# One block per row pair: packing the second token half's gemm blocks and depthwise convolution at the front of the expert rows

**Profile.** The page is one execution under the profiler, slowest core; times in us unless marked ns, Lnnn a source line. Parts: engine busy times, 40 slices in busy tenths (PEclk is TensorE's granted clock), DMA queues, the critical chain, the costliest instruction groups (busy, mean ns, idle before and its releaser), DMA issues.

```text
span 2817.4 us, 24016 instructions
## 1 busy us (share of the span) xinstructions
PE 2459.5 (87%) x7738; PEld 1387.5 (49%) x7738; DVE 1611.6 (57%) x3512; ACT 703.2 (25%) x1985; POOL 605.5 (21%) x612
## 2 busy tenths in 40 slices
PE   4998696778999999898989998799989887777776
PEld 2442395753444454486866664365444442333232
DVE  4740674442555610183347878776666666677664
ACT  2112021222001000111233333333433332333232
POOL 1100000000000000000123334443444444444441
PEclk7998597699999989999999999999999999999999
DMA  6541000202444412153489999999999999999996
GB/s 252 179 164 45 0 0 0 60 32 66 162 145 154 164 65 72 43 151 103 157 363 401 418 419 420 418 413 417 420 416 420 419 416 422 411 421 422 415 415 258
DMA packets 124244, 714.27 MB, mean 254 GB/s; under 512 B 13406, under 2 KB 17502, under 8 KB 58348
## 3 DMA queue, kind: packets, MB, share of 16 engines
q0 software_dynamic: 87552, 587.24, 51.3%
q1 hardware_dynamic: 36588, 125.75, 13.0%
HBM read 710.84 MB, written 2.10 MB: 253 GB/s over the span
## 4 chain that ended last, share of the span: by engine, by line
PE 52%; DMA 21%; DVE 6%; ACT 3%; issue 1%; POOL 0%; DVEq 0%; ACTq 0%; POOLq 0%
PE PS L483 52%; DMA arena<-experts_dram,ecur 21%; DVE arena L1855 2%; DVE arena L1312 1%; ACT arena L1227 1%; ACT L1223 0%; DMA ring<-query_dram 0%; ACT const L1231 0%; DVE arena L1562 0%; ACT const L1229 0%; DVE xT L1312 0%; PE PS L696 0%; ACT arena L1223 0%; DVE arena L1318 0%; DVE hT L1312 0%
## 5 line engine op out<-in xcount | busy, mean ns | idle before, releaser
L483 PE MATMUL PS<-arena,const 128*128 128x512 f32 (+2 forms) x2140 | 979.9, 607 | 199.3 <-ACT const L1231 167.6
L483 PE MATMUL PS<-hT,ring 128*128 128x256 f32 (+1 forms) x2880 | 874.8, 462 | 24.0 <-ACT hT L971 14.6
L1855 DVE CUSTOM_DVE_ANT_0 arena<-arena 128x1024 f32<-128x1024 f32 x512 | 626.7, 1224 | 364.7 <-DMA arena<-experts_dram,ecur 361.3
L1966 POOL DMA_INDIRECT arena<-experts_dram,ecur x512 | 554.5, 1083 | 1244.1 <-PE PS L483 798.2
L483 PEld LDWEIGHTS PS<-arena,const 128*128 128x128 f32 x2140 | 404.9, 197 | 714.3 <-issue 442.9
L483 PEld LDWEIGHTS PS<-hT,ring 128*128 128x128 f32 x2880 | 548.5, 191 | 355.0 <-issue 304.2
L483 PE MATMUL PS<-arena,ring 128*128 128x512 f32 (+2 forms) x736 | 270.1, 534 | 12.3 <-DVE arena L1318 7.9
L1223 ACT ACTIVATE arena<-arena 128x2 f32<-128x2 f32 x256 | 51.9, 203 | 714.1 <-DVE arena L1855 713.7
L483 PEld LDWEIGHTS PS<-arena,ring 128*128 128x128 f32 x736 | 146.7, 220 | 135.5 <-issue 126.8
L483 PE MATMUL PS<-arena 128*128 128x128 f32 (+2 forms) x1216 | 181.9, 314 | 23.3 <-DVE arena L1312 8.7
L483 PEld LDWEIGHTS PS<-arena 128*128 128x128 f32 x1216 | 166.2, 215 | 42.2 <-issue 17.3
(11 more groups left out here) (204 smaller groups left out, 1427.4 us busy)
## 6 DMA issues: line engine op xcount, KB each, us to landing
arena<-ada_dram POOLq DMA_DIRECT2D x96, 512.0 KB, 5.1
ring<-w_in_dram SPq DMA_DIRECT2D x80, 512.0 KB, 6.5
ring<-up_dram SPq DMA_DIRECT2D x44, 512.0 KB, 3.6
ring<-query_dram SPq DMA_DIRECT2D x32, 512.0 KB
ring<-w_out_dram SPq DMA_DIRECT2D x24, 512.0 KB, 3.6
ring<-down_dram SPq DMA_DIRECT2D x16, 704.0 KB, 4.0
ring<-branch_dram SPq DMA_DIRECT2D x16, 512.0 KB
arena<-experts_dram,ecur POOLq DMA_INDIRECT x512
```

Source lines behind the costliest of these rows:

```text
L483: return nc.tensor.matmul(o, l, r, start=start, stop=stop)
L1855: V.tensor_tensor_reduce(out=u, in0=u, in1=hrow[:, (r // HEADS) % 2, :], scale=1.0, scalar=0.0, op0=MUL, op1=ADD, accum_out=dots[:, p % NB ...
L1966: nc.gpsimd.indirect_dma_start(out=ring_e[:, g % RING, :], out_offset=None, in_=a["experts"], in_offset=bass.IndirectOffsetOnAxis(ap=ecur[ ...
```

**Timings so far.**

- median of 3 runs: 2821.16 us (2820.5 to 2821.98)
- the profiled execution: 2819.05 us, span 2817.4 us
- TensorE busy: 2459.5 us (87%)
- VectorE busy: 1611.6 us (57%)
- ScalarE busy: 703.2 us (25%)
- expert row loads: 512, from 1413.6 us on
- DMA over the span: 714.27 MB, mean 254 GB/s

**Reference program.**

```python
def second_block(x, c, ...):
    h = rmsnorm_2(x, norm1_g[l]) * (1.0 + scale1) + shift1
    proj = h @ w_in[l] + b_in[l]                  # 28 blocks of 128 columns
    p, a, g = proj[..., :512], proj[..., 512:1536], proj[..., 1536:]
    y_pool = pool_branch(p, pool_w[l], pool_scale[l], pool_up[l])
    y_conv = conformer_branch(a, dw_kernel[l], dw_bias[l], conv_ln_g[l], conv_ln_b[l], conv_out[l])  # depthwise, 31 taps
    merged = jax.nn.sigmoid(g[..., :D_MODEL]) * y_pool + jax.nn.sigmoid(g[..., D_MODEL:]) * y_conv
    x = x + gate1 * (merged @ w_out[l])
    h2 = rmsnorm_2(x, norm2_g[l]) * (1.0 + scale2) + shift2
    x = x + gate2 * peer(h2, w_query[l], sub_keys_1[l], sub_keys_2[l], expert_u[l], expert_v[l])
    return rmsnorm_2(x, final_g)

def chunk_fn(hc):                                 # in peer: 128 tokens
    q = (hc @ w_query).reshape(PEER_CHUNK, PEER_HEADS, PEER_KEY_DIM)
    ...                                           # 16 of 16,384 experts for each token and each of 8 heads
    u = jnp.take(expert_u, experts, axis=0)
    act = jax.nn.gelu(jnp.einsum('chkd,cd->chk', u, hc))
    v = jnp.take(expert_v, experts, axis=0)
    return jnp.einsum('chk,chkd->cd', gate * act, v)
```

**Change tried.** It changes only the lists of pair numbers. The 28 input blocks went to pairs 6 to 46 at two blocks in three pairs and now go to pairs 8 to 35, one each. The 124 taps of the depthwise convolution went three a pair from pair 18 and now go six a pair from pair 17. The layer norm moves from pair 61 to 40. The branch blocks went to pairs 70 to 80 and now go to 49 to 56; the output blocks from 84 to 94 to 60 to 67, one each; the norm behind them from 97 to 70. The first four queries of the second half move from pairs 102 to 108 to 75 to 81; the other twelve stay. The order in which weights stream follows the same lists.

```diff
-WIN_AT = [6 + 3 * m // 2 for m in range(28)]
-POOL_AT = [16 + 3 * g for g in range(4)]
-DW_AT = [18 + i // 3 for i in range(4 * TAPS)]
-LN_AT = 61
-BRANCH_AT = [70 + 3 * m // 2 for m in range(KT)]
-WOUT_AT = [84 + 3 * m // 2 for m in range(KT)]
-NORM_AT = 97
+WIN_AT = [8 + m for m in range(28)]
+POOL_AT = [17 + 3 * g for g in range(4)]
+DW_AT = [17 + i // 6 for i in range(4 * TAPS)]
+LN_AT = 40
+BRANCH_AT = [49 + m for m in range(KT)]
+WOUT_AT = [60 + m for m in range(KT)]
+NORM_AT = 70
 QUERY_AT = [{m: 2 * (m - EARLY) + 1 for m in range(EARLY, 16)},
-            {m: 102 + 2 * m if m < 4 else 112 + 4 * (m - 4) for m in range(16)}]
+            {m: 75 + 2 * m if m < 4 else 112 + 4 * (m - 4) for m in range(16)}]
```

**Predicted.** The prediction took TensorE and the DMA engines as both full where the change acts. 29 us lost on 44 pairs, less 18 us softened by the ring, leaves 11; taps add about 6: +17 us, 2838 us, range 2821 to 2864.

**After the run.** Run time went up by 0.59%.

| | before | after |
|---|---|---|
| median | 2820.83 us (2819.52 to 2821.98) | 2838.22 us (2834.38 to 2839.25) |
| the profiled execution's span | 2817.4 us | 2836.7 us |

The ratio is 1.0059, 95% interval 1.0042 to 1.0077: 17 us slower.

What follows compares the result with a forecast made beforehand.

Steps and rivals of the forecast that it cites:

- The old spacing was balanced: Input blocks at two in three pairs: TensorE and DMA both full; a whole block a pair loses 0.67 us of DMA time.
- What the pairs behind it save gives nothing more back: Pairs after the packed blocks: DMA-bound at 5.04 us, so the 29 us lost on 44 pairs is not recovered there.
- the ring of nine rows: Start of each packed phase: rows in flight soften the loss, 8 us for input blocks, 5 us per 8-block phase, 18 together.
- the term of about nothing: Packed branch and output phases, 8 blocks each: 0.67 us lost a pair, less 5 us softened in each phase.
- Six taps a pair add about 6 us: Packed taps: VectorE needs 6.3 us a pair, close under 6.96; uneven pairs and two tap pairs behind the last block add 6 us.
- The other side: Whole kernel: front's excess fully absorbed, stretches freed of blocks at 421 instead of 417 GB/s, 2815 us; chance of faster 0.07.

**Why the prediction was right.**

The time was forecast at 2838 us and measured at 2838.22 us. The direction and its cause were right; the agreement of the sum is partly luck, as some of its terms were off and cancelled. Below, a row pair is two expert row loads with their dot products and four matmuls, a block is one of the second half's 8-matmul products with 512 KB of weights, and the lag is how much later than in the kernel before a pair's dot products start.

**The main cause.** A row pair that carries a whole block of the second half needs more TensorE time than DMA time, 28 times in a row, and the DMA engines, which in the kernel before move 410 to 421 GB/s in every stretch of 50 or 100 us read between 1500 and 2700 us, run short. The timeline of the kernel after has the matmuls of one pair, those of its input block and those of the next pair:

```profile
1600.14 3.60 PE L483 MATMUL PS<-arena,const 128*128 128x512 f32 x8
...
1603.57 3.62 PE L483 MATMUL PS<-hT,ring 128*128 128x256 f32 x16
...
1607.03 3.60 PE L483 MATMUL PS<-arena,const 128*128 128x512 f32 x8
```

From start to start that is 3.43 + 3.46 = 6.89 us without a gap. The DMA needs 2.10 MB of rows and 0.52 MB of weights, 6.3 us at 418 GB/s. Measured, a pair in the middle of the input phase (pairs 20 to 36) takes 6.80 us, for 5.88 us before with two blocks in three pairs, and the engines move 373 to 378 GB/s for 418. With the 28 input blocks packed alone the kernel took 2833.0 us, 14.5 us over the 2818.5 us of the kernel before; with six or four of the eight matmuls in each packed block, everything else as in the change, it took 2819.1 and 2820.2 us.

**"The old spacing was balanced": right.** At two blocks in three pairs TensorE had no idle time from 1550 to 1650 us, and the DMA engines were at 418 to 419 GB/s in the same windows. With both full, putting more of TensorE's work into each pair had nothing to gain there.

**"What the pairs behind it save gives nothing more back": right in the result, but the account left something out.** There is a saving: pairs 76 to 112 took 184.1 us for 202.7. It is the weights of the branch and output blocks and the first queries, which now move earlier: by pair 72 the kernel after had loaded 16 blocks of weights more than the kernel before, 20 us at 418 GB/s, and by pair 112 as many. So the lag rises from 23 us at pair 48 to 40 at pair 72, and is 19 at pair 112. With the input blocks left in their old places and half of the matmuls in these 16 blocks, weights loaded in full, the lag still went from 5 us to 20 and back to 0. From pair 112 on both kernels need 734 to 735 us: from 2300 to 2400 us the DMA engines move 419 GB/s, in the kernel before 418, and nothing is caught up.

**The terms.** The input phase was forecast at 28 x 0.67 us less 8 us that the ring of nine rows softens, 11 us; packed alone it cost 14.5 us. The excess of a pair was rather 0.62 us (6.89 less 6.27), 17 us in all, so the ring gave back about 3 us and not 8. The branch and output phases were forecast at about nothing net (16 x 0.67 = 11 less 10). What the rest of the change costs depends on how the input blocks lie. With the input blocks packed but cut to six or four matmuls, it cost 0.6 and 1.7 us in all, within the noise. With the input blocks in their old places it cost 6.7 us, and 2.3 us when the 16 blocks ran half of their matmuls. Over the input blocks packed alone, the whole change was 1 us slower by the ratios to the kernel before (1.0055 and 1.0059) and 5 us by the times. So the term of about nothing stands for a cost somewhere between 1 and 7 us.

**"Six taps a pair add about 6 us": wrong.** Packed alone, the taps changed nothing: 2820.0 us, ratio 1.0005 (0.9994 to 1.0016). VectorE's busy time of about 6.2 us a pair was foreseen well (48.2 us in each 50, at 6.44 us a pair), and its dot products fell 11 us behind by pair 36, but they were level again eight pairs later. TensorE had had a stock of rows ready: it freed a row 17.9 us behind its dot product at pair 17 and 6.4 us behind it at pair 36, while the transfers went on at 405 to 418 GB/s. In the change itself TensorE, at 6.9 us a pair, is slower than VectorE, and the taps hide: at pair 40 the lag is 26 us, and 25 us with the input blocks packed and the taps left at three a pair.

**The other side.** The forecast's way to a faster kernel was that the ring absorbs all of the excess and the stretches freed of blocks run at 421 GB/s for 417. The ring did not absorb the excess of 28 pairs in a row. A freed stretch, 1900 to 2000 us, did go from 417 to 421 GB/s, but that is 1 us in 100, against an excess of 17 us.

**What stays open.** Why the rest of the change costs 6.7 us with the input blocks in their old places and 0.6 to 1.7 us with them packed and light, and how that divides between the branch and output blocks and the layer norm that moved to pair 40. Some 4 us of lag appear at pairs 44 to 48, behind the norm's new place (with the input blocks in their old places the lag at pair 48 is 5.3 us, and 1.1 us where the taps alone were packed), but the kernel before has its norm at pair 61 and may pay for it there. A kernel with only the norm moved was not tried.

**The TensorE time of a pair and a block.** The Trainium skill, "TensorE: Matmul & The Clock Gate", in "Wait — 56ns, not 53.3ns?", gives the distance between matmuls at the full clock as N / 2.4 GHz plus about 2.5 ns, and the Trainium skill, "FP8 and Floating Point Precision", "TensorE Precision Notes", gives true FP32 four passes through the array. By these pages an estimate for a pair is 4 x 4 x 215.7 ns = 3.45 us and for a block 8 x 4 x 109.2 ns = 3.49 us; the trace agrees, with 3.43 and 3.46 us at a granted clock of 1.00. The Trainium skill, "DMA: Bandwidth & Descriptors", "Where 436 GB/s comes from", puts the ceiling of the 16 ports at 435.2 GB/s; the highest rate in any window of 50 us of these runs is 423 GB/s, which stays under it.

**What to carry to other kernels.**

Where work is spread beside a stream of transfers, compare for each step the engine's time with the time of that step's bytes, and pack only up to the point where they are equal: here one block in each pair is 6.9 us against 6.3, two blocks in three pairs 5.8 against 5.9. Above it the loss here was the excess times the number of steps in a row (28 x 0.62 = 17 us), less what the ring gave back (3 us); later steps that are bound by the transfers return nothing of it. A lag that comes from transfers made earlier is no loss: it goes again where they used to be. A delay on an engine that runs ahead of the limiting one (11 us of late dot products here) is no loss, so judge by the end of the stage and by the GB/s, not by the largest lag.

**What the runs showed of the hardware.**

TensorE "busy 50.00 of 50" says little about reserve: it stood in the kernel before, in the change and with six of eight matmuls, at 418, 373 and 418 GB/s. And a DMA share of 0.97 to 1.01 covered rates from 373 to 421 GB/s, so the share did not tell a starved stretch from a full one where GB/s did: in the starved one there were fewer 8 KB packets (1827 for 2166 in 50 us), but each lasted longer (344 ns for 314 on average).
